# Sample columns split on chip, whole-tile scaling, and spread turns of keys and values in a one-core decoder step

**Profiler page.** How to read it: one execution, slowest core, us unless ns; L and a number is a source line. 1 busy time by engine, 2 the same in 40 slices (tenths; PEclk the granted TensorE clock), 3 DMA queues, 4 the chain that set the end, 5 groups by cost and what they waited for, 6 DMA issues and landing times.

```text
span 1840.5 us, 26573 instructions
## 1 busy us (share of the span) xinstructions
PE 1738.7 (94%) x10546; PEld 1621.5 (88%) x10546; DVE 964.6 (52%) x1574; ACT 570.4 (31%) x856; POOL 236.3 (13%) x236
## 2 busy tenths in 40 slices
PE   4999989998999999999999999999997799999996
PEld 3899979997999999999999999956665699999996
DVE  6511156666886664657564765565565321211465
ACT  6311245551111111111112111167774312212443
POOL 5300000003000000314151520030003000000021
PEclk9999989999999999999999999999999899999998
DMA  7142232313322223223232323162468732222585
GB/s 247 35 120 79 74 91 70 92 40 104 79 83 69 69 69 113 70 100 111 72 122 82 123 70 123 45 173 71 127 196 253 259 86 58 61 66 58 148 254 189
DMA packets 252784, 200.07 MB, mean 109 GB/s; under 512 B 25424, under 2 KB 233928, under 8 KB 249991
## 3 DMA queue, kind: packets, MB, share of 16 engines
q1 hardware_dynamic: 236785, 146.12, 28.4%
q10 hardware_dynamic: 10590, 38.79, 5.6%
q0 software_dynamic: 5312, 13.83, 2.4%
HBM read 156.24 MB, written 42.90 MB: 108 GB/s over the span
## 4 chain that ended last, share of the span: by engine, by line
PE 82%; DVE 5%; issue 4%; ACT 3%; DMA 3%; SPq 2%; POOLq 0%; POOL 0%; ACTq 0%; DVEq 0%
PE ps L375 49%; PE ps L1931 19%; PE ps L1840 3%; PE ps L1826 3%; PE ps L1695 3%; PE ps L1854 2%; PE ps L1775 1%; DMA qraw<-proj_scratch 1%; PE ps L1985 1%; DVE wlo L345 1%; DVE alo L1249 1%; DMA orow<-mix_scratch 1%; DVE xt L1269 1%; DVE score L1357 1%; DMA xt<-x_prompt 1%
## 5 line engine op out<-in xcount | busy, mean ns | idle before, releaser
L345 DVE TENSOR_TENSOR wlo<-wraw,whi 128x1024 fp32r<-128x1024 f32 x152 | 195.2, 1285 | 632.9 <-ACT whi L336 632.6
L375 PE MATMUL ps<-ahi,whi 128*128 128x344 f32 (+3 forms) x1984 | 442.9, 327 | 5.7 <-ACT stage L576 2.9
L375 PE MATMUL ps<-ahi,wlo 128*128 128x344 f32 (+3 forms) x1984 | 439.1, 325 | 0.0
L375 PE MATMUL ps<-alo,whi 128*128 128x344 f32 (+3 forms) x1984 | 438.2, 324 | 0.0
L375 PEld LDWEIGHTS ps<-ahi,whi 128*128 128x128 f32 x1984 | 340.3, 190 | 12.0 <-ACT stage L576 4.4
L375 PEld LDWEIGHTS ps<-alo,whi 128*128 128x128 f32 x1984 | 340.3, 189 | 0.0
L375 PEld LDWEIGHTS ps<-ahi,wlo 128*128 128x128 f32 x1984 | 339.8, 189 | 0.0
L1931 PE MATMUL ps<-oparts,whi 128*128 128x376 f32 (+1 forms) x1536 | 322.4, 324 | 8.7 <-DVE oparts L1499 8.7
L336 ACT ACTIVATE whi<-wraw 128x1024 fp32r<-128x1024 f32 x152 | 160.9, 1059 | 474.2 <-PE ps L375 317.6
L1931 PEld LDWEIGHTS ps<-oparts,whi 128*128 128x128 f32 x1536 | 261.0, 189 | 10.9 <-DVE oparts L1499 6.8
L1931 PE MATMUL ps<-oparts,wlo 128*128 128x376 f32 (+1 forms) x768 | 204.7, 321 | 0.0
(11 more groups left out here) (222 smaller groups left out, 1638.4 us busy)
## 6 DMA issues: line engine op xcount, KB each, us to landing
wraw<-w_in SPq DMA_DIRECT2D x88, 512.0 KB, 3.8
wraw<-w_out SPq DMA_DIRECT2D x64, 512.0 KB, 4.5
proj_scratch<-stage ACTq DMA_DIRECT2D x36, 524.0 KB, 2.7
orow<-mix_scratch SPq DMA_DIRECT2D x16, 524.0 KB, 5.5
xt<-x_prompt SPq DMA_DIRECT2D x7, 1024.0 KB, 5.3
qraw<-proj_scratch SPq DMA_DIRECT2D x24, 256.0 KB, 4.6
fh<-x_prompt SPq DMA_DIRECT2D x5, 1024.0 KB, 8.6
y_prompt<-fh ACTq DMA_DIRECT2D x5, 1024.0 KB, 4.5
```

Of the source, the lines that this page charges most:

```text
L345: nc.vector.tensor_tensor(lo[:, s, :, 0:width], wraw[:, 2 * p + s, :, 0:width], hi[:, s, :, 0:width].bitcast(F32), ALU.subtract).then_inc( ...
L375: last = nc.tensor.matmul(ps[0:width, 3 * pair(n) + c, 0:tn], w[:, s, k, 0:width], m[:, a, t0:t0 + tn], start=(a == 0 and w is hi and m is ...
```

**Starting point.**

| what | us |
|---|---|
| median of 3 runs (lowest, highest) | 1843.67 (1840.53, 1853.49) |
| the profiled execution | 1842.46 |
| its span, first to last instruction | 1840.5 |
| TensorE busy in the span | 1738.7 (94%) |
| VectorE, ScalarE, GpSimd busy | 964.6, 570.4, 236.3 |

**Task.**

```python
u, z_pool, q, k, v, z_attn, qi, ki, wi = split(rmsnorm(h, norm_g) @ w_in)     # 5712 columns
o_pool = per_group_linear(mean_window(u) - u) * pool_scale * silu(z_pool)       # windows 2, 4, 8, 16
idx    = top_k(sum_h(wi * relu(qi @ ki.T)), 256)                                # indexer, causal
o_attn = softmax(q @ k[idx] * 128**-0.5 - slope * distance) @ v[idx]            # 8 heads, 2 KV heads
h      = h + concat(o_pool, o_attn * silu(z_attn)) @ w_out                      # 2048 x 2048
y      = rmsnorm(h, final_norm_g)                                               # meta rows dropped
```

**Patch.**

- **Loader.** Four slots of `xt`. The first tile is loaded in column halves ahead of all else on SP; the constants and the page table are issued by ScalarE; the first weights are loaded behind tile 3. ScalarE runs its Squares two tiles ahead (`square(i + 2)` stands ahead of `turned_hi(i)`). GpSimd makes mean and `mean ** -0.5` (`ALU.pow`) in two small steps; VectorE scales all 2048 columns in one instruction. Turns, copies and low parts go in halves of 1024 columns (two banks).
- **Start of attention.** Ten turns (`TURNS`: values first, two tiles each) in place of nine; two stand ahead of the scores, the others follow one a step (`turn_rows(k + 2)`), three banks in turn. ScalarE keeps seven of them, VectorE three. Keys are split by KV head; the last projection block is evacuated between the two. `qin` and `zin` change places in memory, and the first query loads stand ahead of the value load on SP. The stores of the new keys and values wait for all ten.
- **Samples and output.** GpSimd issues its value loads of sequences 3, 6 and 7 after the probabilities of the wide tiles, and 0, 1, 2, 4, 5 after the last; sequence 2 waits for the last gate. The attention rows are loaded without the sample columns (`width_of`), in a new order, without waiting for the samples' result; the sample columns are split from `osamp` on chip (`os_hi`, `os_lo`). Positions 3 to 6 of unit 0 stand between the value sums and the turn of the samples' result. Residual rows are loaded after the last operand.
- **Final norm.** Sum by one reduce, mean by one step, the power on GpSimd (`roots`); ScalarE's root and VectorE's refining steps are gone.

The diff, cut to what the sections speak of (not in the order of the file; the programs are, one after another: loader on SP, ScalarE, VectorE, GpSimd; start of attention with its tables, ScalarE, VectorE, TensorE; samples and output with their order, GpSimd, SP, ScalarE, TensorE; final norm on VectorE, GpSimd):

```diff
             for i in range(NTILE):
-                if i >= 3:
-                    sp.wait_ge(S["x_turned"], 4 * (i - 2))
+                if i >= XSLOTS:
+                    sp.wait_ge(S["x_turned"], 2 * (i - XSLOTS + 1))
+                if i == 0:
+                    for half, arrived in ((0, "x_first"), (1, "x_in0")):
+                        cols = slice(D // 2 * half, D // 2 * half + D // 2)
...
-                if i == 2:
+                if i == 3:
                     load_block(sp, 0, w_in[0, :, C_KI:DIN], WIDTH0, guard=False)
...
+            square(0)
+            square(1)
             for i in range(NTILE):
...
+                if i + 2 < NTILE:
+                    square(i + 2)
+                turned_hi(i)
...
-                x = xt[0:n, i % 3, 0:DSPLIT]
-                nc.vector.scalar_tensor_tensor(out=x, in0=x, scalar=col[5], in1=gb[0:n, 0:DSPLIT], op0=ALU.mult,
+                x = xt[0:n, i % XSLOTS, :]
+                nc.vector.scalar_tensor_tensor(out=x, in0=x, scalar=nst[0:n, 2, i:i + 1], in1=gb[0:n, :], op0=ALU.mult,
                                                op1=ALU.mult).then_inc(S["x_scaled"], 1)
...
+                pool.wait_ge(S["x_sq"], i + 1)
+                if i == 0:
+                    chain(nc.gpsimd.tensor_tensor(nst[:, 0, 0:1], nst[:, 3, 0:1], nst[:, 4, 0:1], ALU.add))
+                chain(nc.gpsimd.tensor_scalar(mean, nst[0:n, 0, i:i + 1], 1.0 / D, EPS, ALU.mult, ALU.add))
+                nc.gpsimd.tensor_tensor(inverse, mean, cst[0:n, K_POWER:K_POWER + 1], ALU.pow).then_inc(S["x_rms"], 1)
...
+        TURNS = [(kv, i) for kv in (1, 0) for i in range(0, NTILE, 2)]
+        DVE_TURNS = (4, 6, 8)
+        ACT_TURNS = tuple(x for x in range(len(TURNS)) if x not in DVE_TURNS)
...
             query_parts(0)
+            key_hi(0)
+            n = B_OUT - 1
+            evacuate(act, n, func=ACT.Silu)
+            key_hi(1)
+            store_block(act, n, proj[128 * (n - B_MAIN):128 * (n - B_MAIN) + 128, :])
             nc.scalar.activation(knew[:, :, :], kin[:, :, L:T], ACT.Copy).then_inc(S["knew_kept"], 1)
+            keep_turned(0)
+            keep_turned(1)
...
+                if k == 1:
+                    keep_turned(2)
...
+                if k in (2, 4, 6):
+                    keep_turned(k + 1)
+                if k == 6:
+                    keep_turned(9)
...
+                if k == 1:
+                    key_rest(1)
+                if k in (3, 5, 6):
+                    x = DVE_TURNS[(3, 5, 6).index(k)]
+                    dve.wait_ge(S["kv_turned"], x + 1)
+                    nc.vector.tensor_copy(*turned_rows(x)).then_inc(S["kvtok_kept1"], 1)
...
+            turn_rows(0)
+            turn_rows(1)
+            pe.wait_ge(S["evac"], B_OUT - 1)
...
                 if k < NHEAD:
                     scores(k)
+                if k < 7:
+                    turn_rows(k + 2)
+                if k == 6:
+                    turn_rows(9)
...
+        OPERAND_ORDER = [2, 3, 0, 1, 4, 5, 6, 11, 12, 7, 8, 9, 13, 14, 15, 10]
...
+            pool.wait_ge(S["p_turned"], blocks_to(WIDE))
+            for b in EARLY_VALUES:
+                load_values(pool, b, 1)
             pool.wait_ge(S["p_turned"], blocks_to(len(AUNITS)))
-            for b in (0, 1, 2, 3, 6, 7, 4, 5):
+            for b in (0, 1, 2, 4, 5):
                 load_values(pool, b, 1)
...
+            for n in range(6, KT):
+                sp.wait_ge(S["o_lo"], n - 3)
+                load_operand(n)
+            sp.wait_ge(S["os_lo"], 1)
+            for t in range(3, 6):
+                load_early_x(t)
             sp.wait_ge(S["o_lo"], KT)
             for t in range(3):
                 load_early_x(t)
...
+            act.wait_ge(S["sgated"], 1)
+            nc.scalar.activation(ohi[:, POOLW // 128:KT, L:T], osamp[:, :, :], ACT.Copy).then_inc(S["os_hi"], 1)
...
             pe.wait_ge(S["evac"], before(B_OUT) + 1)
-            pe.wait_ge(S["w_lo"], 2 * B_OUT + 1)
+            pe.wait_ge(S["w_lo"], 2 * B_OUT + 2)
...
+            for n0 in range(3, 7):
+                multiply(0, n0)
             pe.wait_ge(S["so_copied"], 2)
...
+            for n0 in range(7, KT):
+                last = multiply(0, n0)
...
+                chain(nc.vector.tensor_reduce(fst[:, 4, tiles], fst[:, 0:4, tiles].rearrange("p r t -> p t r"), AX.X, ALU.add))
+                nc.vector.tensor_scalar(fst[:, 5, tiles], fst[:, 4, tiles], 1.0 / D, EPS, ALU.mult, ALU.add
+                                        ).then_inc(S["f_mean"], 1)
...
+                nc.gpsimd.tensor_tensor(fst[:, 9, tiles], fst[:, 5, tiles],
+                                        cst[:, K_POWER:K_POWER + 6 - 3 * c], ALU.pow).then_inc(S["f_scale"], 1)
```

342 lines of the change are left out of this document (171 added, 171 removed).

**Effect.** The kernel now needs 1.6% less time.

| | before | after |
|---|---|---|
| median of 4 runs (lowest, highest), us | 1842.43 (1840.53, 1853.49) | 1814.35 (1811.31, 1820.34) |
| the profiled execution, us | 1842.46 | 1815.29 |
| its span, us | 1840.5 | 1813.6 |

The ratio is 0.984, 95% interval 0.9815 to 0.9864: 1.6% faster. 1812.0 had been forecast, in a range of 1803 to 1823. (Three of the four runs of the kernel before are those of the table ahead; the fourth took 1841.20.)

What follows compares the result with a forecast made beforehand. TensorE was taken as the bound, so only its lost time at loader, start of attention, handover and tail could be won: 4.4 + 4.5 + 20.5 + 1.1 = 30.5, 1842.5 - 30.5 = 1812.0 us, range 1803 to 1823.

Steps and rivals of the forecast that it cites:

- A, the loader: Loader: scalings 4.8 us apart in place of 5.51 and an earlier start; 4.4 us gained, bounds 1.3 and 6.
- The price of the power: GpSimd's power step in loader and final norm: between 0.24 and 4.72 us, taken near the low end.
- rival (5): Loader: a long power on GpSimd sets the pace, power + 0.6; at 9 us a power 1851 us; chance 0.04.
- Rival (4): Loader, tile 0: GpSimd's first call costs 6 us, half covered by tile 1's late load; 1815 us; chance 0.04.
- B, the start of attention: Start of attention: first score step 8.9 us earlier, part lost between the steps; 4.5 us gained, bounds 8.9 and 2.4.
- C, the handover: Sample attention to first output units: value wait gone, operands earlier, 21.7 us, less 1.2 stall; 20.5 us gained.
- the ring of operand loads: Handover: four-deep ring, 3.9 us a load, 1.7 us an operand for positions 8 to 15; position 15 at 1438.4.
- Rival (1): Handover: operand loads stay slow, 6.5 us each, with a full stall of 2.3; C gives 14.3; 1818.2 us; chance 0.12.
- The stall for the third unit's weights: Third output unit: weights queued behind 6 MB of residual rows stall TensorE between none and 2.3 us; 1.2 taken.
- D, the tail: Final norm: 1.92 us from sum of squares to scaling shrinks; 1.1 us gained, bounds 1.5 and a loss of 3.
- Rival (2): Handover: the wait for values stays, bound by the memory's rate; C gives 10; 1822.5 us; chance 0.07.
- rival (3): Loader and start of attention: A and B give nothing, saved VectorE time returns elsewhere; 1821 us; chance 0.07.

Runs made afterwards that it cites:

- four_edits: Changed kernel with two more operands placed early, third unit's weights ahead of half the residual rows, turn 8 copied first, first weights behind tile 4: 1808.42 us.
- weights_later: Changed kernel with the first two weight blocks issued by SP behind tile 4 of the loader in place of tile 3: 1816.39 us.
- pow5: Changed kernel with the power step on GpSimd done five times in place of once, in loader and final norm: 1833.17 us.
- turns_first: Changed kernel with all ten turns of values and keys, and their copies, ahead of the first scores again: 1820.55 us.
- keep_8_first: Changed kernel with VectorE copying turn 8 before it normalises in step 6, not after: 1814.25 us.
- values_late: Changed kernel with GpSimd issuing its value loads of all eight sequences after the last turned probability again, in the old order: 1827.48 us.
- before_values: Kernel before, with only GpSimd's value loads of sequences 3, 6 and 7 issued after the wide tiles' probabilities, the other five after the last: 1831.57 us.
- columns_by_memory: Changed kernel with the sample columns stored to memory and the attention rows loaded whole behind that store, as before: 1823.52 us.
- ready_first: Changed kernel with operand parts laid out so that two more operands have a place before the first value sum: 1814.25 us.
- weights_2_first: Changed kernel with the third unit's weights issued ahead of the last 3 MB of residual rows in place of behind them: 1812.13 us.

**Why the prediction was right, and where not.**

The forecast held (1814.35 for 1812.0), and the places that it named are those where the time came from. In its list of signs, though, three went the wrong way: two waits for operands above 1 us (1.07 and 2.20), a wait of the third unit for its weights (1.1), and a granted clock of 0.54 from 1427.6 to 1431.3. By its own steps:

**A, the loader (4.4 forecast, 5.13 measured): right in pace, with errors that cancel.** The pace of 4.8 us a tile was met (4.72 and 4.75), and tile 2's scaling came at 21.96, forecast 21.9. The start was put too early: the first scaling began at 11.89, not 10.2, because the second half of the first tile landed at 9.39 and not at 7.9. Nor could it have come before 11.75, when the norm weights (`gb`, 1 MB behind the first tile on SP) landed, which the prediction did not look at; in `four_edits` the first scaling waits for that load, up to 11.15. Neither is on the chain, which goes through tile 4's load. That late load was put, together with TensorE's own work, at 0.4 us; it cost 1.3 (`weights_later`). On the other side the two tiles with a weight split in front of them came 5.66 us apart and not the 6.99 of before, where 0.7 had been taken for each, since the pace behind them is 4.53 and the splits are shorter as well: 1.22 us each, 1.56 before (40.13), when a step of GpSimd ran beside them (39.34 to 40.61). By tile 7's scaling VectorE had won 5.67 us (55.50 to 49.83); from 48.93 on the chain is TensorE's own work, and 5.13 are left at the end.

The price of the power was taken near the right end: 0.55 us, between 0.24 and 4.72. But rival (5) put the point from which it decides wrongly. It let GpSimd's pace be the power plus 0.6; `pow5` shows that a step of GpSimd that meets VectorE's scaling is held until its end (2.35 us), so by an estimate from these rows (4.72 a tile, less 2.35 and 0.24 of handovers) the loader is GpSimd's from about 2 us a power on, not from 4.2. The Trainium skill, "Trainium Architecture — The Big Picture", section "What this means for kernel authors", has VectorE and GpSimd contend for a shared pair of SBUF ports that is locked, not split. The trace agrees: the row at 22.55 above took 1.81 us and ended with VectorE's scaling. Rival (5)'s 1851 also leaves out the tail, where the power is on the chain: four more of them cost 3.7 us there.

Rival (4) was a first call on GpSimd that costs 6 us. The first power took 0.55 us and the scaling began 0.1 us behind it. The Trainium skill, "GPSIMD Engine Reference", section "Instruction dispatch", has about 6 us for the first call of a freshly loaded kernel; the trace shows no such cost for this step.

**B, the start of attention (4.5 forecast; 4.57 up to the first weighted values): the sum is right, its terms are not.** The earlier first step was right (8.52 for 8.9). What comes back between the steps was put too high: 15.39 us for the seven steps, not 17.2; `turns_first` has 13.29 with nothing between them, so 2.1 us of copies show, where "nearly all of VectorE's 3.2 and 1.2 of ScalarE's 3.3" had been taken. What ate the difference was missing: the copy of turn 8 stands in VectorE's line ahead of the bank that the turned probabilities want, which is 0.85 of the 15.39 (14.54 in `keep_8_first`), and behind that wait the matmuls run at half clock, so the stage up to the first weighted values, where no loss was forecast, takes 1.39 longer. Undoing the spread costs 3.3 us (`turns_first`), so most of B is the spread. The remaining 1.3 fall to the split of the keys in halves and the earlier queries by subtraction only; no run undoes those.

**C, the handover (20.5 forecast, 17.2 measured up to the third unit).** The mechanism was right in three steps: the wait for values is gone (10.0 us by `values_late`, 11.1 by `before_values`; 8.9 + 1.8 had been forecast), the loads no longer stand behind the samples' result (8.3 by `columns_by_memory`), and the residual rows delay the third unit's weights (1.4 us; 1.2 had been forecast). The term that was mis-sized is the end of the ring of operand loads. A load was put at 3.9 us and the first unit's end at 25 us behind the first value sum; it came at 28.6. The ring started where the prediction had it, and its last load, position 15's, was issued 18.8 us behind the first value sum (18.9 by the forecast's pace). But from that issue to the end of the unit it took 9.7 us, where 6.0 had been left: the load 4.95 (the median of the ten in this stretch is 5.0, the longest 6.0), the two parts 2.4, and then TensorE was behind, since it had waited 2.20 us for position 13 and lost 1.7 more to half clock. Rival (1), with 6.5 us a load, was nearer in time, but longer loads are not what decides: in `ready_first` they are as long (5.2 us in the median) and unit 0 ends at 24.35, because the last one is issued 16.0 us behind the first value sum. In the changed kernel ScalarE waits 4.55 us for the value sums in front of four copies, no slot comes free, and the DMA engines all but stand still for 3.6 us (15 GB/s). The prediction did not ask what they would do until the ring starts.

The stall for the third unit's weights lay between nothing and 2.3 us, as forecast, in the changed kernel (1.1) and in four of its variants with the same order of these loads. It was 2.9 in `turns_first` and 4.6 in `ready_first` and in `pow5`, with 1.7 us lost to half clock behind it in these two. From the first residual load to the landing of the weights it took 24.1 us in the changed kernel, with 328 GB/s moved in that stretch, operands among them. The Trainium skill, "DMA: Bandwidth & Descriptors", section "Specifications", has about 358 GB/s for a core; the estimate from it, 18 us and no stall, counted the 6.5 MB alone. The measured time decides: there is a stall, unless the weights stand ahead.

**D, the tail (1.1 forecast, 0.57 measured).** The chain of five small steps is gone, but the power on three columns took 0.86 us, 0.98 with its two handovers, where 0.4 had been taken.

Rival (2) is out by two runs, rival (3) by the loader's and the start's own stages.

**What to carry to other kernels.**

When a wait is taken out of a handover, list the transfers behind it in their order and ask of each which buffer it needs and who frees it: here two edits won 10 and 8 us, a third won 4 and lost it to the next load in the queue, and only with that load moved forward did it count in the stages (5.0 us). A small step on GpSimd is priced with what VectorE does at that moment, not with its own row alone. And a stage should be compared from timeline to timeline: single edits of 2 us could be read there to a tenth, while the totals moved by as much from one execution to the next.

**What the runs showed that was not expected.**

A wait of TensorE can cost more than its length, and how much differs from execution to execution. Behind the same wait of 2.48 us at the start of attention the granted clock was at half for 3.4 us in four traces (that of the changed kernel, `columns_by_memory`, `weights_2_first`, `pow5`) and for 6.8 in four others (`ready_first` among them); behind the wait of 1.6 us, with turn 8 copied first, for some 10 in `keep_8_first` and not at all in `four_edits`. From the first turned probabilities to the first value sum these last two take 204.4 and 200.1 us, so one wait cost between nothing and 4.3 us beside itself. In the kernel before the matmuls behind its wait of 1.84 us at that place ran at 1.00; in `before_values`, which shares that code, half clock lasted some 30 us and the stage 12.3 longer (210.14 for 197.88). What decides whether and for how long the clock falls, no run here shows. The projection stage, which no edit here touches but at its first weights, ran from 1088.4 to 1095.1 us.

SP stood 15.2 us in the issue of four weight loads (4.99 to 20.18) while 3 MB of tiles were in flight ahead of them; one of the four took 9.85 us. An issue is not a fixed 0.4 us: whatever is behind it in the program of that engine waits as well, here tile 4.
